# Narrow state-space matmuls set between the wide matmuls of a tape tile, LRU gates four quarters apart, and the samples' attention steps moved (eight cores of a Trainium2 chip)

## The chip, the cores and the metric

The program runs on all 8 cores of one Trainium2 chip at once, each core on its own part of the batch. The time is that of the device in microseconds (us), of the slowest core. The engines are named as in the profile: PE (TensorE matmuls) and PEld (its weight loads), DVE (VectorE), ACT (ScalarE), POOL (GpSimd) and SP (SyncE, which here only issues DMAs); "SPq" and "DVEq" are the instruction queues of SP and DVE.

## The reference: one decoder layer

One layer of a hybrid decoder is run on a prompt of 1024 tokens and on 8 samples of 4 tokens each, with the same weights:

```python
h = rms_norm(x); P = h @ w_in              # columns: rglru x | s5 u | q | k | v | 3 gates
# A: width-4 causal convolution, gates r and i (block-diagonal), a = exp(-8 softplus(-L) r), scan
# B: S5: 32 groups x 16 channels, 64 complex states a group, scan, Re(C s) + D u, gelu, GLU
# C: dilated window attention, 12 heads x 64, windows (128,1), (512,4), (2048,16)
merged = sum_i sigmoid(gate_i) * (branch_i @ w_proj_i)
x += rms_norm(merged @ w_out);  x += rms_norm(relu(rms_norm(x) @ mlp_w1)^2 @ mlp_w2)
```

All in float32 with float32 inputs.

## The kernel before, and what sets the order of its work

Each core holds a "tape" of 1028 columns: the prompt up to the end of the core's own 128 tokens (zeros in front), and the 4 tokens of its sample. It computes u, the recurrent input, k and v for the whole tape, and everything else (q, gates, projections, MLP) for its own 132 columns alone.

**The tape.** 22 tape tiles of 128 features. A tile is 8 steps of k with 9 wide matmuls each: high and low parts of the operands in fp32r (`w_hi` x `xg_hi`, `w_hi` x `xg_lo`, `w_lo` x `xg_hi`), each for three pieces of 344, 344 and 340 columns. Two k steps, 18 wide matmuls, are a quarter of a tile. The two tiles in flight use PSUM banks 0 to 2 and 3 to 5 in turn; banks 6 and 7 belong to the state-space steps. DVE makes `w_lo` of the next tile (L1102), scales the last tile out of PSUM (L1276, L1278), and does the arithmetic of the branches; ACT makes `w_hi` (L752).

**The order.** There is no scheduler. A Python list, `PROG`, is walked by each engine's program in the same order, and each engine emits its own part of every item. `_at(tick, ...)` puts a side step behind the tape quarter number `tick` (4 times the tile plus the quarter). The state-space (S5) branch goes in six chunks c, four quarters apart: the state step of chunk c stands at tick t = 34 + 4c. Its steps on PE are all in plain float32, in which one matmul is two records of the trace:
- `turn` (L1669): transposes of an input table, to banks 6 and 7;
- `taps` (L1682, L1686): 64x16 and 16x16 blocks of weights; ACT then copies the result into `kpad` (L892), and SP spreads `kpad` into the table `toep` by 8 DMAs (L613);
- `states` (L1700): 128x64 weights over 129 columns; it reads `uch`, which SP fetches by 8 DMAs (`u_load`, L558) once the output step of chunk c-2 has let go of that buffer. DVE then does the scan (`s5_states`);
- `out` (L1715 with `toep`, L1719 with the states): 128x128 and 64x128 weights over 17 columns; ACT reads the result into `yg` (L897).

After them come the RG-LRU steps for six tiles m: `conv` and `scan` on DVE, `gate_r` and `gate_i` on PE (L1732, L1733) into the bank set of the tile that is not being computed, tanh and exp on ACT, `gated` on DVE and `root` on ACT. `gate_r` of tile m stands at tick 64 + 5m, and 89 is behind the tape.

**Behind the tape** 30 "own" products of 132 columns follow (q and gates; two of them to a head pair's step), and between them the attention of six head pairs w (`scores`, L1808 and L1811; `pT`, L1836; `vT`, L1823 to L1827; `pv`, L1847 and L1851) and the attention of the sample (`s_scores` L1874, `s_probs` L1883, `s_values` L1895, `s_out` L1904), which shares the same PSUM banks. Then the projections, the output product and the MLP.

Of the kernel before, what the change touches and what calls it, by code (L numbers as in the profile page):

```python
# [22 lines left out]
P = 128  # L23
# [148 lines left out]
VCOLS = C + 1  # L172
NL = T + CW - 1 + TS
# [52 lines left out]
_late(EARLY - 3, "lru_end", "h_parts")  # L226
_late(EARLY - 1, "far")
# [4 lines left out]
for _w in range(HP):  # L232
    _e = ATT_E + ATT_STEP * _w
    if _w + 1 < HP:
# [5 lines left out]
    _late(_e + 1, *{0: ["s_probs"], 1: ["s_values"], 2: ["s_out"]}.get(_w, []))  # L240
# [38 lines left out]
def hybrid_layer(nc, t):  # L279
    v, s, pe, gp = nc.vector, nc.scalar, nc.tensor, nc.gpsimd  # L280
    with ExitStack() as ctx:
# [250 lines left out]
        def _(sy):  # L532
# [63 lines left out]
            for item in PROG:  # L596
# [10 lines left out]
                elif name == "taps":  # L607
# [6 lines left out]
                elif name == "out" and n + 2 < S5_N:  # L614
# [3 lines left out]
                elif name == "pv":  # L618
                    if n:

                        sy.wait_ge(sa_pv, 1)
                        weight(I_GLU + RAW + n - 1)
# [118 lines left out]
        def _(act):  # L741
# [129 lines left out]
            for item in PROG:  # L871
# [14 lines left out]
                elif name == "taps":  # L886
# [4 lines left out]
                    for j in range(nj):  # L891
                        mm = s.activation(kpad[:, 2 * j:2 * j + 2, 7 * GC:], ps[32 * j:32 * j + GC, 6:8, 0:P], ACT.Copy)  # L892
                    mm.then_inc(s5_kpad, 1)
                elif name == "out":
# [105 lines left out]
        def _(dve):  # L1000
# [496 lines left out]
            for item in PROG:  # L1497
# [27 lines left out]
                elif name == "s_new":  # L1525
# [94 lines left out]
        def _(te):  # L1620
# [11 lines left out]
            def tape_k(n, k):  # L1632

                b = n % 2
                for part, (w, x) in enumerate(((w_hi, xg_hi), (w_hi, xg_lo), (w_lo, xg_hi))):
                    for q, piece in enumerate(PIECES):
                        mm = pe.matmul(set_piece(b, q), w[:, b, k], x[:, k, piece], start=(k == 0 and part == 0), stop=(k == KD - 1 and part == 2))  # L1637
                return mm
# [66 lines left out]
            def outputs(c):  # L1705
# [15 lines left out]
                mm.then_inc(s5_out, 1)  # L1721
# [361 lines left out]
```

## Time and profile before

| | us |
|---|---|
| median of 3 runs (lowest, highest) | 719.54 (717.74, 725.0) |
| the profiled execution: its own time | 726.73 |
| its span on the slowest core (core 2) | 724.6 |
| spans of the other cores | 707.7 to 718.7 |
| PE busy (share of the span) | 633.9 (87%) |
| DVE, ACT, POOL busy | 495.6 (68%), 298.1 (41%), 42.4 (6%) |

The rows further down are all of core 2. A row of the timeline gives the start, the time from the first start to the last end of the instructions merged in it, engine, line, operation, what it writes and reads, the weight block for a matmul (rows*columns), the shape, the count, and in brackets how long the engine was idle before it and what ended that. The ends of matmuls are modelled, so the pace is read from the starts of rows that follow each other.

### The profile page before, as it was taken

What the parts mean: (1) busy time and instruction counts of PE and PEld (TensorE: products, weight loads), DVE (VectorE), ACT (ScalarE), POOL (GpSimd) and SP (SyncE); (2) the same over time, 40 slices, a digit from 0 to 9 for tenths busy, and PEclk for the clock granted to TensorE, in tenths of its full rate; (3) what the DMA queues carried; (4) which work ended last, traced back from release to release, by engine and by line L of the source; (5) the groups of instructions that cost most, each with busy time, mean ns of one, the idle gap of its engine ahead of it and who ended that gap; (6) DMA issues with size and microseconds to landing.
All of it is one profiled execution on the core that took longest, in us unless ns stands there. A gap on an engine that the chain in (4) does not pass through costs nothing.

```text
span 724.6 us, 12153 instructions; the slowest of 8 cores (707.7 to 724.6 us)
## 1 busy us (share of the span) xinstructions
PE 633.9 (87%) x4816; PEld 576.3 (80%) x4816; DVE 495.6 (68%) x1017; ACT 298.1 (41%) x512; POOL 42.4 (6%) x64
## 2 busy tenths in 40 slices
PE   3798899697999998978896697999999879997995
PEld 3698899596989996867886556578999879887995
DVE  2977999899789616677686834234534579998773
ACT  4731001021111203856577443135621576776761
POOL 0000000000000030111103311111000000000000
PEclk9999899897999999998999896968999998886887
DMA  8604355312333363544349814343596879889820
GB/s 238 226 0 95 111 87 163 81 24 81 71 94 90 105 163 123 139 138 139 90 157 294 300 54 142 102 143 135 178 301 186 268 284 321 266 266 302 294 93 30
DMA packets 47351, 115.44 MB, mean 159 GB/s; under 512 B 10896, under 2 KB 20432, under 8 KB 47296
## 3 DMA queue, kind: packets, MB, share of 16 engines
q1 hardware_dynamic: 42816, 98.55, 44.3%
q0 software_dynamic: 4480, 16.12, 7.3%
q8 instruction: 38, 0.62, 0.4%
q14 instruction: 17, 0.14, 0.1%
HBM read 99.72 MB, written 12.84 MB: 155 GB/s over the span
## 4 chain that ended last, share of the span: by engine, by line
PE 48%; DVE 29%; issue 9%; ACT 7%; DMA 5%; SPq 1%; DVEq 0%; POOL 0%; ACTq 0%; POOLq 0%
PE ps L1637 16%; PE ps L1790 7%; PE ps L1766 6%; PE ps L1795 4%; DVE xc L1010 3%; PE ps L1851 2%; DMA x_raw<-in_x 2%; DVE w_lo L1102 2%; DVE xc L1393 2%; PE ps L1874 2%; PE ps L1895 1%; DVE w L1102 1%; DVE sums L1439 1%; DVE ext_lo L1102 1%; PE ps L1847 1%
## 5 line engine op out<-in xcount | busy, mean ns | idle before, releaser
L1637 PE MATMUL ps<-xg_hi,w_hi 128*128 128x344 f32 x528 | 122.0, 341 | 29.6 <-DVE w_lo L1102 19.6
L1637 PEld LDWEIGHTS ps<-xg_hi,w_hi 128*128 128x128 f32 x528 | 92.0, 200 | 33.4 <-DVE w_lo L1102 20.4
L1637 PE MATMUL ps<-xg_lo,w_hi 128*128 128x344 f32 x528 | 118.3, 335 | 0.0
L1637 PE MATMUL ps<-xg_hi,w_lo 128*128 128x344 f32 x528 | 115.7, 329 | 0.0
L1637 PEld LDWEIGHTS ps<-xg_lo,w_hi 128*128 128x128 f32 x528 | 94.7, 201 | 0.0
L1637 PEld LDWEIGHTS ps<-xg_hi,w_lo 128*128 128x128 f32 x528 | 93.1, 198 | 0.0
L752 ACT ACTIVATE w_hi<-w_raw 128x1024 fp32r<-128x1024 f32 x45 | 47.2, 1052 | 75.4 <-PE ps L1637 58.9
L1439 DVE TENSOR_REDUCE sums<-ps 128x132 f32<-128x264 f32 x64 | 27.5, 430 | 35.4 <-PE ps L1795 35.2
L1790 PE MATMUL ps<-h_hl,w_hi 128*128 128x264 f32 x200 | 34.5, 322 | 2.8 <-DVE w L1102 2.8
L1102 DVE TENSOR_TENSOR w<-w_raw,w_hi 128x1024 bf16<-128x1024 f32 x23 | 29.8, 1298 | 10.3 <-ACT w_hi L752 10.3
L1790 PEld LDWEIGHTS ps<-h_hl,w_hi 128*128 128x128 f32 x200 | 29.5, 217 | 4.3 <-issue 4.1
L897 ACT ACTIVATE yg<-ps 128x102 f32<-128x102 f32 (+1 forms) x6 | 1.5, 249 | 74.9 <-PE ps L1719 74.9
L1102 DVE TENSOR_TENSOR w_lo<-w_raw,w_hi 128x1024 fp32r<-128x1024 f32 x22 | 26.8, 1219 | 7.7 <-ACT w_hi L752 7.7
L1790 PE MATMUL ps<-hid_hl,ext_hi 128*128 128x264 f32 x176 | 31.3, 330 | 0.0
L1790 PEld LDWEIGHTS ps<-hid_hl,ext_hi 128*128 128x128 f32 x176 | 27.1, 230 | 0.2
L1102 DVE TENSOR_TENSOR ext_lo<-w_raw,ext_hi 128x1024 bf16<-128x1024 f32 x18 | 21.9, 1222 | 7.6 <-ACT ext_hi L752 7.3
L1102 DVE TENSOR_TENSOR ext_lo<-raw_h,ext_hi 128x1024 bf16<-128x1024 f32 x21 | 25.3, 1220 | 1.5 <-ACT ext_hi L752 1.4
L1790 PE MATMUL ps<-h_hl,ext_hi 128*128 128x264 f32 x144 | 24.2, 318 | 0.0
L752 ACT ACTIVATE ext_hi<-raw_h 128x1024 fp32r<-128x1024 f32 x21 | 21.9, 1051 | 4.9 <-PE ps L1795 3.5
L1010 DVE SCALAR_TENSOR_TENSOR xc<-lx,lru_par,xc 128x1031 f32<-128x1031 f32 x18 | 23.3, 1294 | 0.6
L1276 DVE TENSOR_TENSOR stage<-ps,rstd 128x688 f32<-128x688 f32 x18 | 15.7, 874 | 11.6 <-PE ps L1637 9.1
L664 POOL DMA_DIRECT2D lx<-out_keep x6 | 3.5, 588 | 342.3 <-DVEq L1516 265.3
(335 smaller groups left out, 1225.8 us busy)
## 6 DMA issues: line engine op xcount, KB each, us to landing
w_raw<-in_w SPq DMA_DIRECT2D x86, 512.0 KB, 5.3
raw_h<-in_w SPq DMA_DIRECT2D x35, 512.0 KB, 5.4
out_keep<-stage SPq DMA_DIRECT2D x18, 514.0 KB, 4.6
x_raw<-in_x SPq DMA_DIRECT2D x8, 514.0 KB, 10.9
raw_s<-in_w SPq DMA_DIRECT2D x7, 512.0 KB, 5.8
lx<-out_keep POOLq DMA_DIRECT2D x6, 512.0 KB, 5.2
stage<-out_keep POOLq DMA_DIRECT2D x6, 512.0 KB, 7.1
kv<-out_keep POOLq DMA_DIRECT2D x6, 512.0 KB, 4.8
```

What stands on the lines that cost most here:

```text
L752: s.activation(flat(parts_of(i)[0])[:, 0:cols], raw(i)[:, 0:cols], ACT.Copy).then_inc(w_half, 1)
L1010: step(v.scalar_tensor_tensor(out=out, in0=a, scalar=x, in1=b, op0=op, op1=op2))
L1102: v.tensor_tensor(lo, raw(i)[:, 0:cols], hi.bitcast(F32), ALU.subtract).then_inc(low_weight, 1)
L1276: v.tensor_tensor(row[:, 0:688].rearrange("p (b n) -> p b n", b=2), ps[:, 3 * b:3 * b + 2, 0:344], rstd[:, 0:688].rearrange("p (b n) -> p ...
L1393: step(v.tensor_tensor_scan(out=x[:], data0=a[:], data1=b[:], initial=0.0, op0=ALU.mult, op1=ALU.add))
L1439: v.tensor_reduce(sums[:, e % SUMS], got, AXIS.X, ALU.add).then_inc(own_sum, 1)
L1637: mm = pe.matmul(set_piece(b, q), w[:, b, k], x[:, k, piece], start=(k == 0 and part == 0), stop=(k == KD - 1 and part == 2))
L1766: mm = pe.matmul(ps[:, BANK[e], 0:M], w[:, w0 + k], WHOLE[kind][:, k], start=(k == 0), stop=(k == kts - 1))
L1790: pe.matmul(ps[:, BANK[e], 0:2 * M], w_h[:, w0 + k], hl[:, KD * x + k].rearrange("p a n -> p (a n)"), start=(x == 0 and k == 0), stop=False)
L1795: mm = pe.matmul(ps[:, BANK[e], 0:M], w_l[:, w0 + k], whole[:, KD * x + k], start=False, stop=(x == len(parts) - 1 and k == kts - 1))
L1851: mm = pe.matmul(out[:, cols], vn[0:k, 4 * c + x, rows], pt[0:k, a, P * (2 + c) + RQ * x:P * (2 + c) + RQ * x + RQ], start=False, stop=(c ...
L1874: mm = pe.matmul(ps[0:HQ, bank, cols], sq48[:, h], rhs, start=(h == 0), stop=(h == HP - 1))
```

## The change

1. **Outputs and taps between wide matmuls.** `taps` and `outputs` become generators; `tape` runs one of their pieces after each wide matmul from the fourth of a quarter on. A piece is two matmuls of `toep`, two of the states, or three (in the last chunks two) of the taps. The output step of chunk c-2 and the taps of chunk c are handed to the same quarter, number t - 2. The taps write to columns 384 to 511 of banks 6 and 7, so that both can be in flight.
2. **What reads them** becomes items of its own behind that quarter: `taps_kept` (ACT's copy into `kpad`, and SP's 8 DMAs of `toep`) and then `out_kept` (ACT's `yg`, and SP's `u_load` of the chunk t belongs to). `turn` moves from t - 3 to t - 1.
3. **Gates.** `gate_r` stands at ticks 64, 69, 73, 77, 81, 85 in place of 64, 69, 74, 79, 84, 89, with the steps that hang on it.
4. **Samples.** `s_probs`, `s_values` and `s_out` move from behind an own product, between `pT` and `vT`, to ahead of the next pair's `scores`, one own product later; their spread of q (`q_spread`, on DVE) moves three own products ahead; SP's loads of `raw_e`, which wait for `s_values`, start one pair later.

```diff
 for _c in range(S5_N):
     _t = S5_TICK + S5_STEP * _c
-    _at(_t - 3, "turn", _c)
-    _at(_t - 2, "taps", _c)
+    if _c >= 2:
+        _at(_t - 3, "out", _c - 2)
+    _at(_t - 3, "taps", _c)
+    _at(_t - 2, "taps_kept", _c)
+    if _c >= 2:
+        _at(_t - 2, "out_kept", _c - 2)
+    _at(_t - 1, "turn", _c)
     _at(_t, "states", _c)
-    _at(_t + S5_STEP + 1, "out", _c)
...
-LRU_TICK, LRU_STEP = _t + 4, 5
-for _m in range(T_XA):
-    _t = LRU_TICK + LRU_STEP * _m
+GATE_TICKS = [_t + 4 + x for x in (0, 5, 9, 13, 17, 21)]
+for _m, _t in enumerate(GATE_TICKS):
...
+    _late(_e, *{1: ["s_probs"], 2: ["s_values"], 3: ["s_out"]}.get(_w, []))
     if _w + 1 < HP:
         _late(_e, ("scores", _w + 1))
...
-    _late(_e + 1, *{0: ["s_probs"], 1: ["s_values"], 2: ["s_out"]}.get(_w, []))
...
-            def tape(n, part):
+            def tape(n, part, beside):
...
+                small = (None for steps in beside for _ in steps)
                 for k in (2 * part, 2 * part + 1):
...
+                    for x, (w, xg) in enumerate(((w_hi, xg_hi), (w_hi, xg_lo), (w_lo, xg_hi))):
+                        for q, piece in enumerate(PIECES):
+                            mm = pe.matmul(set_piece(b, q), w[:, b, k], xg[:, k, piece], start=(k == 0 and x == 0),
+                                           stop=(k == KD - 1 and x == 2))
...
+                            if k % 2 or x:
+                                next(small, None)
+                for _ in small:
+                    pass
```

**On PE, from the end of tape tile 9 (tick 39) on**, before: the output step of chunk 0, the turn of chunk 2, the next tile's first quarter, the taps of chunk 2.

```order
L1637 MATMUL ps<-xg_hi,w_lo 128x344 x2
L1637 MATMUL ps<-xg_hi,w_lo 128x340
L1715 MATMUL ps<-uch,toep 128x17 [waits s5_v_read,s5_st,toep_in0]
L1715 MATMUL ps<-uch,toep 128x17 x5
L1719 MATMUL ps<-st,rx 128x17 x12
L1669 MATMUL ps<-ident,wt 128x128 [waits s5_y,s5_wt]
...
L1637 MATMUL ps<-xg_hi,w_hi 128x344 [waits scaled,low_weight]
...
L1682 MATMUL ps<-rx,bb 16x128 [waits s5_wtt,s5_rx]
L1682 MATMUL ps<-rx,bb 16x128 x11
L1686 MATMUL ps<-diag,ident 16x16 x6
```

And now (line numbers of the changed kernel: L1656 the wide matmuls, L1734 and L1739 the output step, L1697 and L1702 the taps):

```order
L1656 MATMUL ps<-xg_hi,w_hi 128x344 [waits scaled,low_weight]
...
L1656 MATMUL ps<-xg_lo,w_hi 128x344
L1734 MATMUL ps<-uch,toep 128x17 [waits s5_v_read,s5_st,toep_in0]
L1734 MATMUL ps<-uch,toep 128x17
L1656 MATMUL ps<-xg_lo,w_hi 128x344
L1734 MATMUL ps<-uch,toep 128x17 x2
...
L1656 MATMUL ps<-xg_hi,w_lo 128x344
L1739 MATMUL ps<-st,rx 128x17 x2
...
L1697 MATMUL ps<-rx,bb 16x128 [waits s5_rx]
...
L1702 MATMUL ps<-diag,ident 16x16 x3
```

What were three blocks is now 15 pieces (9 of the output step, 6 of the taps), each with one wide matmul ahead of it; the turn has moved behind the following quarter.

**On SP, at the same place**, before (`uch` is fetched first, and `toep` spread a quarter later):

```order
L546 DMA out_keep<-stage 128x1028 [waits scaled]
L558 DMA uch<-tmp_u_d 16x6x128 [waits s5_out]
L558 DMA uch<-tmp_u_d 16x6x128 x7
L539 DMA w_raw<-in_w 128x1024 [waits low_weight]
L613 DMA toep<-kpad 16x6x128 [waits s5_out,s5_kpad]
L613 DMA toep<-kpad 16x6x128 x7
```

And now:

```order
L548 DMA w_raw<-in_w 128x1024 [waits low_weight]
L622 DMA toep<-kpad 16x6x128 [waits s5_out,s5_kpad]
L622 DMA toep<-kpad 16x6x128 x7
L567 DMA uch<-tmp_u_d 16x6x128 [waits s5_out]
L567 DMA uch<-tmp_u_d 16x6x128 x7
L555 DMA out_keep<-stage 128x1028 [waits scaled]
```

The 8 DMAs of `uch` now stand behind the 8 of `toep`, which wait for the taps (`s5_kpad`).

**On PE, in the attention, behind `pT` of the first pair**, before:

```order
L1795 MATMUL ps<-h_54,w_81 128x132 x8
L1883 MATMUL ps<-ident,sms 128x48 [waits at_pt,sa_p]
L1883 MATMUL ps<-ident,sms 128x48 x6
L1883 MATMUL ps<-ident,sms 4x48
L1823 MATMUL ps<-ident,stage 128x128 [waits at_vn,sa_pt,at_in1]
```

And now (L1817 the end of an own product, L1845 `vT`, L1905 `s_probs`, L1830 and L1833 `scores`, L1858 `pT`):

```order
L1817 MATMUL ps<-h_54,w_81 128x132 x8
L1905 MATMUL ps<-ident,sms 128x48 [waits at_vn,sa_p]
L1905 MATMUL ps<-ident,sms 128x48 x6
L1905 MATMUL ps<-ident,sms 4x48
L1830 MATMUL ps<-kv_118,q_sb 128x256 [waits at_far,at_max,q_kept,at_in0]
L1830 MATMUL ps<-kv_118,q_sb 128x256 [waits at_max]
L1833 MATMUL ps<-far_k,q_sb 32x192 x8
L1858 MATMUL ps<-ident,sm 128x128 [waits sa_pt,at_pn]
```

The wait for ACT's read of the sample's probabilities (`sa_pt`) has moved from the matmul right behind them to one that has `scores` ahead of it. `s_values` and `s_out` have moved in the same way.

## Rows read from the trace of the kernel before

**Rows 1.** Busy time by stage: window, us, each engine (instructions), PEclk, DMA share, GB/s.

```profile
122.00:262.30 140.30, 127.11 (x1069) 120.34 (x1067) 112.97 (x248) 22.43 (x38) 0.00 (x0) 0.91 0.32 86
...
410.00:515.00 105.00, 94.96 (x727) 70.73 (x728) 41.91 (x94) 39.26 (x83) 13.85 (x13) 0.82 0.39 129
```

**Rows 2.** Timeline of PE: outputs of chunk 0, states of 2, outputs of 1, states of 5.

```profile
167.66 2.67 PE L1715 MATMUL ps<-uch,toep 128*128 128x17 f32 x12 [4.47 <-DVEq L1350]
...
185.76 1.54 PE L1700 MATMUL ps<-uch,wtt 128*64 128x129 f32 x24
...
190.66 1.48 PE L1715 MATMUL ps<-uch,toep 128*128 128x17 f32 x12 [0.34 <-DVEq L1350]
...
243.12 1.10 PE L1700 MATMUL ps<-uch,wtt 128*64 128x129 f32 x16
```

**Rows 3.** Timeline of PE around the output step of chunk 4.

```profile
246.61 0.63 PE L1637 MATMUL ps<-xg_hi,w_lo 128*128 128x344 f32 x3
247.08 0.96 PE L1715 MATMUL ps<-uch,toep 128*128 128x17 f32 x8
247.97 1.07 PE L1719 MATMUL ps<-st,rx 64*128 64x17 f32 x16
...
249.55 0.64 PE L1637 MATMUL ps<-xg_lo,w_hi 128*128 128x344 f32 x3
```

**Rows 4.** Timeline of PE around the taps of chunk 3.

```profile
198.62 0.62 PE L1637 MATMUL ps<-xg_hi,w_lo 128*128 128x344 f32 x3
199.17 0.64 PE L1682 MATMUL ps<-rx,bb 64*16 64x128 f32 x24
...
200.53 0.64 PE L1637 MATMUL ps<-xg_lo,w_hi 128*128 128x344 f32 x3
```

**Rows 5.** Timeline of ACT and SPq, copy and DMAs of chunk 3, `uch` of chunk 4.

```profile
200.07 1.15 ACT L892 ACTIVATE kpad<-ps 16x256 f32<-16x256 f32 x3 [3.39 <-PE ps L1686]
...
201.25 5.11 SPq L613 DMA_DIRECT2D toep<-kpad  x8
...
213.68 3.62 SPq L558 DMA_DIRECT2D uch<-tmp_u_d  x8
```

**Rows 6.** From the answer on the tile uch.

```profile
DMA to landing us min/median/max: 1.8/2.3/5.5
```

**Rows 7.** Timeline of PE, states of chunk 0 and what follows it.

```profile
141.32 2.85 PE L1700 MATMUL ps<-uch,wtt 128*64 128x129 f32 x24 [6.24 <-issue]
...
148.43 0.82 PE L1669 MATMUL ps<-ident,wt 128*128 128x128 f32 x6
```

**Rows 8.** Timeline of PE and DVE, LRU part: a gate; first step of two scans.

```profile
298.43 1.09 PE L1732 MATMUL ps<-xc,lru_w 64*64 64x512 f32 x8
...
300.06 1.23 DVE L1010 SCALAR_TENSOR_TENSOR lb<-la,lb 128x1031 f32<-128x1031 f32 x1
...
319.27 1.23 DVE L1010 SCALAR_TENSOR_TENSOR lb<-la,lb 128x1031 f32<-128x1031 f32 x1 [3.49 <-ACT lb L919]
```

**Rows 9.** Timeline of PE, attention of the prompt and of the samples.

```profile
417.04 10.80 PE L1874 MATMUL ps<-kc,sq 128*48 128x512 f32 x24 [3.20 <-DVE mx L1408]
...
432.55 1.09 PE L1836 MATMUL ps<-ident,sm 128*128 128x128 f32 x8
...
439.61 1.10 PE L1823 MATMUL ps<-ident,stage 128*128 128x128 f32 x4 [3.29 <-issue]
...
454.35 4.72 PE L1895 MATMUL ps<-vc,pts 128*48 128x384 f32 x14
...
485.26 1.09 PE L1847 MATMUL ps<-pt,vn 128*64 128x128 f32 x4 [1.66 <-DVEq L1562]
...
495.64 1.09 PE L1836 MATMUL ps<-ident,sm 128*128 128x128 f32 x8
...
505.28 1.09 PE L1836 MATMUL ps<-ident,sm 128*128 128x128 f32 x8
...
513.80 1.06 PE L1836 MATMUL ps<-ident,sm 128*128 128x128 f32 x8
```

More of the change, by code:

```diff
@@ L172 @@
 VCOLS = C + 1
+TAPS_AT = 512 - P
 NL = T + CW - 1 + TS
@@ L606, in _ @@
                         store(n)
-                elif name == "taps":
+                elif name == "taps_kept":
                     sy.wait_ge(s5_kpad, n + 1)
@@ L613, in _ @@
                         sy.dma_start(toep[tau * GC:(tau + 1) * GC, n % 2, 0:2 * nj], kpad[:, 0:2 * nj, off:off + P]).then_inc(toep_in[n % 2], 16)
-                elif name == "out" and n + 2 < S5_N:
+                elif name == "out_kept" and n + 2 < S5_N:
                     u_load(n + 2)
@@ L618, in _ @@
                 elif name == "pv":
-                    if n:
+                    if n > 1:
                         sy.wait_ge(sa_pv, 1)
-                        weight(I_GLU + RAW + n - 1)
+                        for x in range(n - 2, RAW_E if n == HP - 1 else n - 1):
+                            weight(I_GLU + RAW + x)
                 elif name == "late_loads":
@@ L891, in _ @@
                     for j in range(nj):
[L892 removed]
+                        mm = s.activation(kpad[:, 2 * j:2 * j + 2, 7 * GC:], ps[32 * j:32 * j + GC, 6:8, TAPS_AT:TAPS_AT + P], ACT.Copy)
                     mm.then_inc(s5_kpad, 1)
[L894 removed]
+                elif name == "out_kept":
                     j0, nj = S5_JS[n]
@@ L1630, in read_by @@
                     reader[bank] = (sem, value)
-            def tape_k(n, k):
+            def tape(n, part, beside):
                 b = n % 2
[L1635 to L1638, printed above, removed]
-            def tape(n, part):
                 if part == 0:
                     parts_made(te, n)
-                    for bank in range(3 * (n % 2), 3 * (n % 2) + 3):
+                    for bank in range(3 * b, 3 * b + 3):
                         free(bank)
+                small = (None for steps in beside for _ in steps)
                 for k in (2 * part, 2 * part + 1):
@@ L1676, in taps @@
                 te.wait_ge(s5_rx, c + 1)
-                for bank in (6, 7):
-                    free(bank)
+                if c < 2:
+                    free(6)
+                    free(7)
                 for part in range(2):
@@ L1720, in outputs @@
                                            st[rows, c % 2, part, j, VCOLS - OC:VCOLS], start=False, stop=(part == 1 and j == nj - 1))
-                mm.then_inc(s5_out, 1)
+                        if j == nj - 1 and part == 1:
+                            mm.then_inc(s5_out, 1)
+                        yield
                 read_by((6, 7), s5_y, c + 1)
@@ L1923, in total @@
                 mm.then_inc(done, 1)
-            SIDE_STEPS = {"turn": turn, "taps": taps, "states": states, "out": outputs, "scores": att_scores, "vT": att_values,
+            SIDE_STEPS = {"turn": turn, "states": states, "scores": att_scores, "vT": att_values,
                           "pT": att_turn, "pv": att_out}
@@ L1931, in _ @@
                 if name == "tile":
-                    tape(n, item[2])
+                    tape(n, item[2], beside)
+                    beside = []
+                elif name == "out":
+                    beside.append(outputs(n))
+                elif name == "taps":
+                    beside.append(taps(n))
                 elif name in ("gate_r", "gate_i"):
```

30 lines of the change are left out of this document (20 added, 10 removed).

## The prediction, made before the changed kernel had run

> **What bounds the kernel now.** I read the spans of the cores, then the busy time by stage, then PE's timeline with its waits, and only there DVE, ACT and SP. PE is the bound almost everywhere. In the state-space stretch (122 to 262 us) it is busy for 127.11 of 140.30 us, DVE for 112.97 [rows 1]. DVE is ahead of it or level: once tile 10 has begun, DVE waits for PE's state steps. So a microsecond of PE's order counts there. In the attention (410 to 515 us) PE is busy for 94.96 of 105 us, DVE for 41.91 and ACT for 39.26, but at a mean granted clock of 0.82 [rows 1]: a good third of the stretch at 1.2 GHz. The reader should see there that PE's busy time is not work alone. I sum for core 2, whose span is 724.6 us, the execution's own time 726.73; the median of the runs is 719.54, one percent less, so I add the sum to the median.
>
> **Outputs and taps between wide matmuls: the price on PE.** Wide matmuls come every 0.157 us (from the starts of rows of three each, 0.47 apart). The output step of chunk 4 takes, from the start of the last three wide ones to that of the second three behind it, 249.55 - 246.61 = 2.94 us; less 0.94 for six wide ones, 2.00 [rows 3]. Its `toep` part is (247.97 - 247.08)/8 = 0.11 us a record, for 17 columns, one record after the other; the states part has 16 records in 1.0 us, which go two at a time, 0.11 a pair [rows 3]. So 1.78 us is work and 0.2 us is paid at the borders. The taps of chunk 3 cost 200.53 - 198.62 - 0.94 = 0.97 us [rows 4], with 24 records going six at a time over both halves of the array (0.57 us with a border), then the small diagonal block: 4 x 0.11 and about 0.1 of work, so 0.4 for its borders, one of them inside. To leave wide matmuls for other blocks of weights and come back costs 0.2 to 0.4 us; I take 0.28 a piece.
>
> The Trainium skill (TensorEngine Tiling, Key Properties) says that a change of tiling mode drains TensorE. By it each piece with 64-row blocks between two wide matmuls pays, and the trace agrees.
>
> The changed order makes this trip not once a step but once a piece. `toep` pieces keep the full array: 4 x 0.11, as now. A states piece is 0.22 + 0.28 = 0.50, six of them with three columns of groups (four with two). A taps piece has only one half of the array, so its records go three at a time, 0.22 + 0.28 = 0.50, four of them; two diagonal pieces at about 0.33. The output step comes to 3 x 0.45 + 6 x 0.50 = 4.4 us, against some 2.85 in one block; the taps to 2.7, against 0.97. A shared quarter takes 2.84 + 4.4 + 2.7 = 9.9 us, 3.3 more than its parts do now. The lower bound is nothing more than now (the pieces hide what the blocks don't), the upper one twice that, at 1.2 GHz.
>
> **What is queued behind it on SP.** This is the larger term. States of chunk c need `uch`, 8 DMAs of SP. Now they are issued right after the output step, a quarter and a turn before the taps' own DMAs. In the changed order they stand behind the 8 DMAs of `toep`, and those wait for the taps and ACT's copy. From the end of the shared quarter: 0.2 to ACT, copy 1.15, then `toep` 5.11 us of issue, `uch` 3.62 [rows 5], and 2.3 from the last issue (0.4 before the end) to its landing [rows 6]: 0.2 + 1.15 + 5.11 + 3.2 + 2.3 = 12.0 us. PE has two quarters and the turn to do in it, 2 x 2.84 and six transposes of 0.11, 6.3. So it waits 5.7 us ahead of `states`, in each of chunks 2 to 5, where it waits for nothing now. Behind the waiting matmuls is the whole tape, and DVE's scan waits for the same matmuls.
>
> Cycle from states to states: states and the quarter behind it, 4.6 (185.76 to the outputs at 190.66 less the 0.34 waited [rows 2]), the shared quarter 9.9, then 12.0: 26.4 us. Now it is (243.12 - 185.76)/3 = 19.1 [rows 2]. Three cycles: +21.9. Ahead of them, the first: DVE lets go of the banks at 167.4 (the outputs at 167.66 wait for it [rows 2]), and that is DVE's own chain and stays; then 9.4 (without the three wide ones already done) and 12.0 give 188.8 against 185.76: +3.0. The last two output steps, +0.9 each: +1.8. Taps of chunks 0 and 1 are hidden by PE's waits of 6.24 and 4.47 us for DVE [rows 7, 2]. At full clock: **+27 us**.
>
> Then the clock. After 6.24 us without work, the states of chunk 0 and a quarter took 148.43 - 141.32 = 7.1 us, at 1.2 GHz at first [rows 7], against 4.6: +2.6. A wait of 5.7 us four times: +10. The stretch has a mean clock of 0.91 now [rows 1], some 25 us at 1.2 GHz, which cost 12; those behind narrow blocks, a quarter of it, may go: -3. State-space stretch: **+34**, between +12 (pieces free, no drops) and +55 (the shared quarters at 1.2 GHz).
>
> **Gates.** PE waits at present for tanh of the gate before, where a gate falls into a tile's last quarter. A gate matmul is 1.09 us [rows 8], some 1.45 with its tail and borders; with four quarters PE's share is 4 x 2.84 + 2.9 = 14.3 us a step. But DVE and ACT go round in 319.27 - 300.06 = 19.2 us a scan: scan, convolution, the tile's scaling, gating, and then the wait of 3.49 for ACT's root [rows 8], and the order of these on DVE stays. So PE, now at five quarters with 17 us, runs into this loop at every step; the scans come 0 to 3 us sooner, but the tape ends some 10 us later, with all gates done, where now the last two and some own products around them still follow: 7 of the 10 come back. Net +3, between -3 and +8, and the earlier q spread, off DVE's way to the wait of 3.20 us [rows 9], gives back 2: **+1**.
>
> **Samples' steps.** Now three steps are followed at once by a matmul that needs what they wrote read: 3.29 and 1.66 us [rows 9], and two shorter waits, 7 in all. After the move, a `scores` and more lie between; ACT or DVE reads in about 1 us, `scores` alone is a little more. With the waits the clock goes too, I think: from 495.64 on, without waits, head pairs take 505.28 - 495.64 = 9.64 and the last 8.52 us [rows 9], at full clock though the same narrow matmuls are among them. From `pT` of pair 0 to that of pair 5 is 513.80 - 432.55 = 81.25 us now. Clean: 4 x 9.64 + 8.52, and the sample's steps, two of 4.72 [rows 9] and about 3 for their small rest: 59.5. That is -22. I take **-19**, since the first of them may start at the low clock; bounds -7 (waits alone) and -23.
>
> Sum: 34 + 1 - 19 = +16 us, so 719.5 + 16 = **736 us**.
>
> **The rivals.**
> *A: the narrow pieces hide.* If loads of weights for a piece run under the wide matmul ahead and its own few columns cost nothing, the shared quarter stays near 3 us. For it: a `toep` record is all load, 0.11 us for 17 columns. Against it: that is also what the wide matmul behind must then wait for, and the borders of 0.2 to 0.35 [rows 3, 4]. The cycle would be 4.6 + 3 + 12.0 = 19.6, as now; with a drop after each wait +10, the first chunk -4, less 3: about +3, with attention -19 and gates +1: 704 us. It decides for faster if the shared quarter takes under 5.5 us or so. The Trainium skill (TensorE: Matmul & The Clock Gate, Part 2) says that PE pulls a weight load ahead of running matmuls when it goes to the background buffer; by it this would be the outcome. Only one load is ahead at a time in the rows, whatever the block.
> *B: the wait for `uch` is not there or short,* because SP issues or lands faster than now; then PE's own 3.3 us a cycle remain: 4 x 3.3 + 2, less 3 for drops: +12, and 719.5 + 12 + 1 - 19 = 714. Against it, the issue times of [rows 5], which are the queue's own and show no wait.
> *C: shared quarters at 1.2 GHz.* They have one wide matmul in 0.6 us. Four quarters with 5 more each: +20, 756 us.
> *D: attention gains only its waits,* 7 us, as the clock falls in its narrow blocks anyway: 736 + 12 = 748 us.
>
> **How the numbers follow.** Forecast (725 to 745) 0.50; A 0.13; B 0.15; C 0.12; D 0.10. One percent, 7 us, is about what a measurement tells from no change. Faster (under 712.3): A and a quarter of B, 0.16. Within 1% (to 726.7): the rest of B and the low edge of the forecast, 0.16. Slower: 0.68. The range leaves out half of A and half of C: 708 to 754.
>
> **What the changed profile would show.** `toep` and `uch` back to back on SP, 9 us; PE idle by 5 to 6 us ahead of states in chunks 2 to 5, released by a DMA; shared quarters of 9 to 10 us; state steps 26 us or more apart. Scans 19 us apart, and tape matmuls waiting for ACT behind gates. In the attention no PE wait behind the samples' steps, clock near 1, and 58 to 65 us from first to last `pT`. I would be wrong above all if the shared quarter is short, or if PE does not wait for `uch`.

## The result, and the profile after

The changed kernel is slower by 6%: the ratio of its time to that of the kernel before is 1.062, with a 95% interval of 1.048 to 1.077. On 719.5 us that is 764 us, where 736 was forecast with a range up to 754. Its runs took 760.8 to 792.5 us, median 771.1. (In two of the four, and in some runs of most experiments, one die was disturbed; a ratio leaves such runs out, so it can lie below the ratio of the medians, and of e1 two runs are left, too few for one.) The profiled execution took 760.79 us; its slowest core is core 3.

Busy time by stage of core 3, cut at the states of chunk 0 and of chunk 5, at the end of the tape, and at the first and last `pT`; then two shared quarters. Columns as in [rows 1].

```profile
140.79:291.60 150.81, 128.64 (x798) 103.84 (x798) 84.14 (x193) 17.64 (x30) 0.00 (x0) 0.74 0.22 50
291.60:440.30 148.70, 131.13 (x777) 114.20 (x778) 92.72 (x123) 74.47 (x90) 19.79 (x35) 0.90 0.43 120
440.30:494.50 54.20, 43.29 (x304) 33.94 (x302) 25.91 (x50) 22.59 (x49) 11.50 (x15) 0.84 0.70 220
494.50:554.90 60.40, 59.84 (x590) 47.20 (x583) 30.47 (x64) 31.30 (x67) 10.97 (x10) 1.00 0.51 164
169.10:182.50 13.40, 13.40 (x76) 8.19 (x76) 10.34 (x23) 1.03 (x3) 0.00 (x0) 0.50 0.00 0
...
201.70:214.00 12.30, 12.30 (x89) 7.50 (x87) 9.95 (x25) 0.73 (x2) 0.00 (x0) 0.70 0.00 1
```

The same cut of the kernel before, core 2:

```profile
141.32:243.12 101.80, 94.84 (x799) 89.08 (x799) 83.63 (x190) 18.35 (x31) 0.00 (x0) 0.89 0.28 71
243.12:374.90 131.78, 118.22 (x759) 106.94 (x759) 87.33 (x119) 62.48 (x76) 19.34 (x34) 0.95 0.46 135
374.90:432.55 57.65, 44.34 (x324) 32.51 (x322) 34.05 (x59) 32.60 (x62) 11.95 (x16) 0.91 0.68 213
432.55:513.80 81.25, 74.41 (x590) 59.24 (x583) 30.30 (x64) 31.61 (x67) 10.95 (x10) 0.79 0.39 130
```

Read the first rows together. The count of matmul records is the same to one (798 and 799). PE idles for 22.2 us (150.81 - 128.64) against 7.0, and its busy time has grown by 34 us. Most of that growth isn't work: the mean granted clock fell from 0.89 to 0.74. The first shared quarter shows it pure from 169.10 on: PE is busy for all of 13.40 us, at 0.50, which is 1.2 GHz. This fall stands behind a wait of 2.65 us for DVE; the one in the second shared quarter has no wait near it. In the attention the reverse: 81.25 us at 0.79 have become 60.40 us at 1.00.

PE's timeline of core 3: the output step and taps of the first shared quarter, the wait ahead of states of chunk 2, and the second shared quarter, which begins at full clock [answers to rows 2, 3 and 4].

```profile
167.12 0.59 PE L1734 MATMUL ps<-uch,toep 128*128 128x17 f32 x4 [2.65 <-DVEq L1360]
...
170.22 0.61 PE L1739 MATMUL ps<-st,rx 64*128 64x17 f32 x4
170.77 0.65 PE L1656 MATMUL ps<-xg_hi,w_lo 128*128 128x340 f32 x1
171.35 0.61 PE L1739 MATMUL ps<-st,rx 64*128 64x17 f32 x4
...
181.14 0.25 PE L1702 MATMUL ps<-diag,ident 16*16 16x16 f32 x6
181.32 1.23 PE L1656 MATMUL ps<-xg_hi,w_hi 128*128 128x344 f32 x3
...
194.01 2.85 PE L1719 MATMUL ps<-uch,wtt 128*64 128x129 f32 x24 [3.96 <-issue]
...
201.08 0.64 PE L1656 MATMUL ps<-xg_hi,w_hi 128*128 128x344 f32 x3
...
201.71 0.51 PE L1734 MATMUL ps<-uch,toep 128*128 128x17 f32 x4
...
202.31 0.51 PE L1734 MATMUL ps<-uch,toep 128*128 128x17 f32 x4
...
203.61 0.40 PE L1739 MATMUL ps<-st,rx 64*128 64x17 f32 x4
...
204.29 0.40 PE L1739 MATMUL ps<-st,rx 64*128 64x17 f32 x4
...
206.34 0.40 PE L1739 MATMUL ps<-st,rx 64*128 64x17 f32 x4
...
207.25 0.61 PE L1739 MATMUL ps<-st,rx 64*128 64x17 f32 x4
...
213.84 1.23 PE L1656 MATMUL ps<-xg_hi,w_hi 128*128 128x344 f32 x3
...
228.27 1.13 PE L1719 MATMUL ps<-uch,wtt 128*64 128x129 f32 x8 [6.51 <-issue]
```

The second shared quarter takes 12.8 us (213.84 - 201.08). A `toep` piece with its wide matmul takes 0.60 us at full clock (202.31 - 201.71), a states piece 0.68 (204.29 - 203.61). From 206.6 on the clock is at 1.2 GHz and the pitch is 1.13 (171.35 - 170.22 in the first quarter), though PE had waited for nothing since 194.0.

SP's queue ahead of the wait at 194.01 [answers to rows 5]: `uch` is behind `toep` and ends at 191.97, 2.0 us before the states.

```profile
182.62 5.45 SPq L622 DMA_DIRECT2D toep<-kpad  x8
188.11 3.86 SPq L567 DMA_DIRECT2D uch<-tmp_u_d  x8
```

PE's waits on core 3 from 135 to 440 us: line, releaser, us in total, times, longest.

```profile
PE ps L1719 <- issue: 23.9, 5, 6.5
PE ps L1754 <- ACT la L810: 14.1, 4, 6.1
PE ps L1754 <- DVE stage L1288: 3.4, 1, 3.4
PE ps L1734 <- DVEq L1360: 2.6, 1, 2.6
```

Four of the five waits ahead of states are those for `uch`, 3.96, 6.51, 3.64 and 5.46 us; the fifth is the old one of chunk 0 [rows 7]. The 14.1 us are gates (L1754), four times.

DVE's first step of two scans that follow each other [answers to rows 8], 19.2 us apart as before:

```profile
374.34 1.23 DVE L1020 SCALAR_TENSOR_TENSOR lb<-la,lb 128x1031 f32<-128x1031 f32 x1 [3.50 <-ACT lb L929]
393.56 1.23 DVE L1020 SCALAR_TENSOR_TENSOR lb<-la,lb 128x1031 f32<-128x1031 f32 x1 [3.50 <-ACT lb L929]
```

And PE in the attention [answers to rows 9]: `vT` waits 0.56 us in place of 3.29, `s_probs` and `s_out` wait for nothing.

```profile
494.48 1.09 PE L1858 MATMUL ps<-ident,sm 128*128 128x128 f32 x8
497.58 0.72 PE L1845 MATMUL ps<-ident,stage 128*128 128x128 f32 x4 [0.56 <-issue]
...
503.73 0.62 PE L1905 MATMUL ps<-ident,sms 48*128 48x48 f32 x7
...
534.31 1.39 PE L1926 MATMUL ps<-tsel,sms 48*128 48x4 f32 x11
```

### The profile page after: what moved, and what is told of

It is laid out like the page before. It is cut to its first block, busy times and chain, and to the rows that moved or that the text cites. A ratio compares the mean times of both kernels' runs of the same rounds, so it can differ in the third digit from the quotient of the medians.

```text
span 758.8 us, 12148 instructions; the slowest of 8 cores (743.3 to 758.8 us)
## 1 busy us (share of the span) xinstructions
PE 652.7 (86%) x4816; PEld 574.0 (76%) x4816; DVE 493.0 (65%) x1017; ACT 298.8 (39%) x512; POOL 42.5 (6%) x64
## 4 chain that ended last, share of the span: by engine, by line
PE 51%; DVE 25%; issue 10%; DMA 7%; ACT 5%; SPq 1%; POOL 0%; DVEq 0%; ACTq 0%; POOLq 0%
PE ps L1656 19%; PE ps L1788 7%; PE ps L1812 7%; PE ps L1817 3%; DVE xc L1020 3%; DMA w_raw<-in_w 2%; DVE w_lo L1112 2%; PE ps L1719 2%; PE ps L1739 2%; PE ps L1873 2%; DMA x_raw<-in_x 2%; PE ps L1917 1%; DVE sums L1449 1%; DVE ext_lo L1112 1%; PE ps L1697 1%
## 5 line engine op out<-in xcount | busy, mean ns | idle before, releaser
L1656 PE MATMUL ps<-xg_hi,w_hi 128*128 128x344 f32 x528 | 131.5, 359 | 24.5 <-DVE w_lo L1112 20.0
L1656 PE MATMUL ps<-xg_lo,w_hi 128*128 128x344 f32 x528 | 129.7, 350 | 0.0
L1656 PE MATMUL ps<-xg_hi,w_lo 128*128 128x344 f32 x528 | 128.8, 347 | 0.0
L1656 PEld LDWEIGHTS ps<-xg_hi,w_hi 128*128 128x128 f32 x528 | 97.8, 212 | 29.0 <-DVE w_lo L1112 20.9
L1656 PEld LDWEIGHTS ps<-xg_lo,w_hi 128*128 128x128 f32 x528 | 99.3, 209 | 4.3 <-issue 4.1
L1656 PEld LDWEIGHTS ps<-xg_hi,w_lo 128*128 128x128 f32 x528 | 97.1, 205 | 4.7 <-issue 4.1
L1449 DVE TENSOR_REDUCE sums<-ps 128x132 f32<-128x264 f32 x64 | 27.4, 429 | 26.5 <-PE ps L1817 26.4
L1112 DVE TENSOR_TENSOR w<-w_raw,w_hi 128x1024 bf16<-128x1024 f32 x23 | 28.3, 1232 | 18.6 <-ACT w_hi L762 18.5
L1048 DVE TENSOR_TENSOR t<-ph,ps 128x384 f32<-128x384 f32 (+1 forms) x18 | 8.6, 508 | 46.8 <-PE ps L1719 46.6
L1719 PE MATMUL ps<-uch,wtt 128*64 128x129 f32 x128 | 14.1, 398 | 23.9 <-issue 23.9
L1719 PEld LDWEIGHTS ps<-uch,wtt 128*64 128x64 f32 x128 | 11.9, 208 | 25.4 <-issue 25.4
L1754 PE MATMUL ps<-xc,lru_w 64*64 64x512 f32 x96 | 15.9, 733 | 17.5 <-ACT la L810 14.1
L1286 DVE TENSOR_TENSOR stage<-ps,rstd 128x688 f32<-128x688 f32 x18 | 15.7, 875 | 19.8 <-PE ps L1656 17.2
L902 ACT ACTIVATE kpad<-ps 16x256 f32<-16x256 f32 x16 | 6.0, 375 | 56.9 <-PE ps L1702 56.8
L1788 PE MATMUL ps<-h_own,w_raw 128*128 128x132 f32 x128 | 18.3, 312 | 9.0 <-DMA w_raw<-in_w 9.0
L1112 DVE TENSOR_TENSOR ext_lo<-w_raw,ext_hi 128x1024 bf16<-128x1024 f32 x18 | 21.9, 1220 | 6.0 <-ACT ext_hi L762 6.0
```

What stands on the lines that cost most here:

```text
L1112: v.tensor_tensor(lo, raw(i)[:, 0:cols], hi.bitcast(F32), ALU.subtract).then_inc(low_weight, 1)
L1286: v.tensor_tensor(row[:, 0:688].rearrange("p (b n) -> p b n", b=2), ps[:, 3 * b:3 * b + 2, 0:344], rstd[:, 0:688].rearrange("p (b n) -> p ...
L1449: v.tensor_reduce(sums[:, e % SUMS], got, AXIS.X, ALU.add).then_inc(own_sum, 1)
L1656: mm = pe.matmul(set_piece(b, q), w[:, b, k], xg[:, k, piece], start=(k == 0 and x == 0), stop=(k == KD - 1 and x == 2))
L1719: mm = pe.matmul(ps[rows, 6 + part, VCOLS * j:VCOLS * (j + 1)], wtt[:, part, j, rows], uch[:, c % 2, 2 * j + a, 0:VCOLS], start=True, stop ...
L1754: pe.matmul(ps[halves[a ^ q], 3 * b + q, :], lru_w[rows, m, cols], xc[m % 2][rows, 512 * q:512 * q + 512], start=True, stop=True)
```

## The experiments

Cores differ by some 10 us in a run, since the clock falls at other moments on each. So the table has means over the eight cores, read from the start of the same steps and from the granted clock of each core. A cell is the length of the stretch / of it at 1.2 GHz / PE without an instruction (gaps over 0.3 us). "Work" is the length less the idle time, and less half of the time at 1.2 GHz that is not idle: an estimate of what the same matmuls take at full clock, somewhat low for rows of pieces if their pitch grows by less than 2 at 1.2 GHz.

| | ratio to before | states 0 to states 5 | work | states 5 to end of tape | to first pT | first to last pT |
|---|---|---|---|---|---|---|
| before | 1 | 101.8 / 23.3 / 7.6 | 83.6 | 129.9 / 14.5 / 11.4 | 57.6 | 77.6 |
| changed | 1.062 | 148.1 / 75.6 / 19.4 | 94.1 | 148.4 / 31.7 / 17.5 | 51.5 | 60.4 |
| e1 blocks | (722.9 us) | 119.2 / 35.3 / 23.3 | 82.0 | 140.0 / 23.5 / 14.3 | 51.8 | 60.4 |
| e2 uch first | 1.024 | 125.8 / 58.7 / 2.1 | 94.4 | 146.3 / 27.7 / 17.0 | 51.5 | 60.4 |
| e3 both | 0.968 | 93.3 / 14.5 / 2.9 | 83.1 | 138.7 / 18.8 / 15.6 | 53.1 | 60.4 |
| e4 samples alone | 0.971 | 101.6 / 22.9 / 7.6 | 83.7 | 130.6 / 16.2 / 11.5 | 55.8 | 60.4 |
| e5 gates alone | 1.013 | 102.6 / 25.4 / 7.6 | 83.4 | 140.7 / 21.8 / 15.9 | 56.2 | 76.1 |
| e6 e3, old gates | 0.963 | 92.7 / 12.3 / 3.1 | 83.5 | 130.6 / 15.8 / 11.6 | 55.2 | 60.4 |
| e7 e2, taps whole | 1.009 | 112.0 / 42.3 / 4.1 | 87.3 | 143.7 / 23.9 / 16.7 | 51.5 | 60.4 |
| e8 e2, outputs whole | 1.005 | 113.4 / 42.5 / 2.5 | 89.7 | 143.1 / 24.3 / 17.7 | 52.9 | 60.4 |
| e9 two quarters | 1.026 | 126.3 / 39.6 / 9.7 | 98.4 | 144.0 / 23.0 / 16.6 | 53.4 | 60.4 |
| e10 e6, turn back | 0.972 | 100.7 / 22.2 / 7.7 | 82.5 | 129.5 / 14.1 / 11.3 | 55.4 | 60.4 |
| e11 e6, gate_i late | 0.979 | 93.7 / 15.9 / 2.7 | 83.0 | 135.4 / 18.3 / 14.7 | 60.3 | 60.4 |
| e12 e7, spaced | 0.998 | 106.2 / 26.6 / 4.8 | 89.0 | 144.1 / 21.3 / 18.2 | 52.4 | 60.4 |

Behind the last `pT` all of them take 204 to 205 us. The profiled execution of before takes 209 there, since six of its cores were granted 0.81 in stretches of it; those 5 us belong to no change.

**e1 to e3: pieces or queue?**

```diff
# e1, and in e3
-                            if k % 2 or x:
-                                next(small, None)
# e2, and in e3 (SP)
                 elif name == "taps_kept":
+                    if n >= 2:
+                        u_load(n)
                     sy.wait_ge(s5_kpad, n + 1)
...
-                elif name == "out_kept" and n + 2 < S5_N:
-                    u_load(n + 2)
```

> The changed kernel with the output step and the taps no longer between the wide matmuls but in a row at the end of the same quarter; SP's order as changed (toep ahead of uch). Theory P (the pieces cost most, because the shared quarters run at 1.2 GHz): shared quarters of some 6 us in place of 15, cycle of states 34 to 25 us, so five shared quarters give back 35 to 40 us: 733 us, with the wait ahead of states still there and longer (5 to 6 us). Theory Q (the queue of SP costs most): the shared quarter shrinks but the wait stays and the cycle keeps to 30 us: 755 us.

> The changed kernel with one thing undone: SP issues the 8 DMAs of uch ahead of the 8 of toep. Theory Q: four waits of 4 to 6 us ahead of states go, and with them the slow clock behind each: 771 - 4 x 7 = 743 us. Theory P: the waits go (under 1 us ahead of states), but PE then comes to the next shared quarter sooner and spends its time at 1.2 GHz there: 755 to 760 us.

> Both undone: output step and taps in a row at the end of the quarter, and uch ahead of toep on SP; gates and samples' steps as changed. If P and Q together are the whole loss of the state-space stretch, the cycle of states is back at 19 to 20 us and the state-space stretch as long as before the change; then 719.5 - 18 (samples' steps) + 1 to 15 (gates) = 703 to 717 us. If something else of parts 1 and 2 costs (the place of the turn, the later outputs), it stays above 720 us.

e1 took 720.9 and 724.9 us (the table has their mean), e2 1.024 (interval 1.016 to 1.031), about 737 us, e3 0.968 (0.962 to 0.973), 697.8 us. Neither theory alone is right. With blocks, the queue order is worth 119.2 - 93.3 = 25.9 us; with pieces 22.3. The pieces cost 32.5 us with `uch` first and 28.9 with it last. e3 is below what was expected, 8.5 us shorter from states to states than before the change. The stage rows of the slowest cores tell the two losses apart, columns as above. e1, core 3:

```profile
140.30:265.00 124.70, 99.27 (x798) 94.04 (x798) 84.13 (x193) 17.66 (x30) 0.00 (x0) 0.80 0.26 61
```

e2, core 3:

```profile
141.30:265.60 124.30, 121.65 (x798) 97.41 (x798) 84.15 (x193) 17.64 (x30) 0.00 (x0) 0.78 0.24 59
```

e3, core 7:

```profile
140.90:233.60 92.70, 89.41 (x799) 84.60 (x800) 82.62 (x185) 17.64 (x30) 0.00 (x0) 0.93 0.34 78
```

e1 and e2 are equally long there. e1 idles for 25.4 us (its waits ahead of states are 25.7, four of them, the longest 8.0), e2 for 2.7. e2 has a PE that is hardly idle, and the lower clock of the two. In PE's timeline of e3, core 7, a shared quarter's narrow work is one row after the other:

```profile
206.30 1.41 PE L1732 MATMUL ps<-uch,toep 128*128 128x17 f32 x12
207.64 1.52 PE L1737 MATMUL ps<-st,rx 64*128 64x17 f32 x24
209.08 0.63 PE L1695 MATMUL ps<-rx,bb 64*16 64x128 f32 x16
209.64 0.27 PE L1700 MATMUL ps<-diag,ident 16*16 16x16 f32 x8
209.84 0.73 PE L1656 MATMUL ps<-xg_hi,w_hi 128*128 128x344 f32 x3
```

3.54 us (209.84 - 206.30), against some 7 for the same work in pieces at full clock: 3 x 0.44 and 6 x 0.52 for the output step (the pitches above, less a wide matmul of 0.157) and, by the forecast's sizes, 2.7 for the taps.

**e4 and e5: parts 4 and 3 alone**, each on the kernel before.

```diff
# e4; the earlier q_spread and the later raw_e as in the changed kernel
...
+    _late(_e, *{1: ["s_probs"], 2: ["s_values"], 3: ["s_out"]}.get(_w, []))
     if _w + 1 < HP:
         _late(_e, ("scores", _w + 1))
...
-    _late(_e + 1, *{0: ["s_probs"], 1: ["s_values"], 2: ["s_out"]}.get(_w, []))
# e5
-LRU_TICK, LRU_STEP = _t + 4, 5
-for _m in range(T_XA):
-    _t = LRU_TICK + LRU_STEP * _m
+GATE_TICKS = [_t + 4 + x for x in (0, 5, 9, 13, 17, 21)]
+for _m, _t in enumerate(GATE_TICKS):
```

> The kernel before with part 4 alone (the samples' steps ahead of the next pair's scores, the earlier q_spread, the later raw_e loads). As forecast: 19 us less, 700.5 us, and 58 to 65 us from the first pT to the last. Rival: the waits are made up for elsewhere and only 7 us come back, 712 us. In the run of the changed kernel that stretch was 60 us, which speaks for the first.

> The kernel before with part 3 alone (gate_r at ticks 64, 69, 73, 77, 81, 85). As forecast: +1 us, between -3 and +8: 720.5 us; the stretch from the last states to the end of the tape grows by about 10 us and most comes back between the tape and the first pT. Rival, from the runs so far (with blocks that stretch is 8 us longer than before the change and the next 3 us shorter): +5 us, 725 us.

e4: 699.5 us, 0.971 (0.966 to 0.976). The attention takes 60.4 us on every core, as in the changed kernel, without a microsecond at 1.2 GHz (25.6 before) and with 0.5 us idle (6.8). Of the 17.2 us, 6.3 are waits and some 11.6 the clock outside them ((25.6 - 2.3)/2, since 2.3 us of the waits were at 1.2 GHz too). e5: 728.1 us, 1.013 (1.004 to 1.023), some +9.5 us (by the interval +3 to +16): more than either expectation. The stretch to the end of the tape is 10.8 us longer, of which 4.5 idle, 4.0 clock (half of what was added at 1.2 GHz outside the idle time) and 2.4 work, that of the two gates that are now ahead of it; only 1.4 come back by the first `pT`. PE's waits of e5, core 3, from 246 to 443 us:

```profile
PE ps L1731 <- ACT la L799: 14.1, 4, 6.1
```

The gates wait for ACT's tanh for 14.1 us, as in the changed kernel. Before, on core 2 from 243 to 433 us, it was 4.5 at gates and 5.2 at the tape matmuls behind them.

**e6: e3 with the old gate ticks.**

> e3 (output step and taps in a row at the end of one quarter, uch ahead of toep, samples' steps as changed) with the gates back at ticks 64, 69, 74, 79, 84, 89. If the gates four quarters apart cost 5 us there, 693 us; if they cost nothing and the longer stretch behind the last states comes from the last two output steps, 698 us as e3.

690.5 us, 0.963 (0.956 to 0.970): the fastest of all. Against e3 the last stretches give back 8.1 and take 2.1, so the gates cost 6 to 7 us here too. Its stages on core 3:

```profile
141.10:233.70 92.60, 89.44 (x798) 83.90 (x798) 82.53 (x185) 17.65 (x30) 0.00 (x0) 0.93 0.41 77
233.70:366.10 132.40, 120.83 (x759) 108.42 (x759) 88.29 (x124) 63.96 (x77) 19.27 (x34) 0.92 0.51 135
```

**e7 and e8: which pieces?** Both are e2, with the yields inside one step taken out.

```diff
# e7, in taps: one piece in place of six
                                       rx[...], start=(part == 0), stop=False)
-                        yield
...
-                    if a:
-                        mm.then_inc(s5_taps, 1)
-                    yield
+                mm.then_inc(s5_taps, 1)
+                yield
# e8, in outputs: one piece in place of nine, in the same way
```

> e2 (pieces between the wide matmuls, uch ahead of toep) with the taps of a chunk as one piece: ten trips a shared quarter in place of fifteen, and the taps' records six at a time again. From first to last states e2 takes 125.9 us and e3, without pieces, 93.3. If each trip costs the same, a third of the difference comes back: 115 us, total 738 us. If what costs is that the quarter as a whole runs at 1.2 GHz, the ten trips left keep it there: 118 to 122 us. If the taps' pieces are the dear ones (records three at a time), 108 us.

> e2 with the output step as one piece instead, taps still in six pieces: seven trips a shared quarter. If each trip costs the same, 93.3 + 7/15 x 32.6 = 108.5 us from first to last states, total 732 us; if the clock goes by how much of the quarter is narrow pieces, it should be granted full speed in some of these quarters, and the stretch takes about 103 us.

724.8 us, 1.009 (1.006 to 1.012), and 722.1 us, 1.005 (1.002 to 1.008). The stretch takes 112.0 and 113.4 us, less than the expectation for equal trips in the first, more in the second. By work, the taps in pieces cost 94.4 - 87.3 = 7.1 us and the outputs 94.4 - 89.7 = 4.7. The time at 1.2 GHz falls by 16 us in either case and stays 28 above e3. So ten of the fifteen pieces (e7), or seven (e8, where the output step is one of them), are enough to lose much of the clock.

**e9 and e12: is it the spacing?** e9 spreads the 15 pieces of e2 over two quarters; e12 puts two or three wide matmuls between the pieces of e7.

```diff
# e12; e9 has the same condition and carries the rest over to the next quarter
-                            if k % 2 or x:
+                            if (x + q) % 2:
                                 next(small, None)
# e9, items
-    _at(_t - 2, "taps_kept", _c)
+    _at(_t - 1, "taps_kept", _c)
...
```

> e2 (pieces between wide matmuls, uch ahead of toep) with the same 15 pieces spread over two quarters of the tape, one after every second wide matmul or so, in place of one after every wide matmul; what reads them stands a quarter later, directly ahead of the turn, which may wait 1 to 2 us for ACT's copy. Work at full clock is that of e2. Theory: the clock falls because pieces follow each other with only one wide matmul between. Then it holds here: from first to last states some 95 us of work, 8 idle and about 20 us at 1.2 GHz (10 us lost), 113 us against 125.9 for e2. Rival: any piece between wide matmuls brings the clock down for as long as the pieces go on, two quarters here: over 75 us at 1.2 GHz and 130 us or more.

> e7 (output step in nine pieces between wide matmuls, taps as one piece, uch ahead of toep) with two or three wide matmuls between pieces in place of one; eight pieces lie between wide matmuls, the last output piece and the taps in a row at the end of the same quarter. Nothing that reads them is moved, so no new wait as in e9. e7 takes 112.0 us from first to last states, 42.3 of it at 1.2 GHz (mean of the cores), e3 93.3 and 14.5. If the clock falls because pieces follow each other with one wide matmul between, most of this goes: about 100 us, with some 20 us at 1.2 GHz, total 709 us. If it falls with any pieces in the quarter, it stays at 110 to 112 us and 40 us at 1.2 GHz, total 722 us.

e9: 1.026 (1.019 to 1.033), 737 us, and 126.3 us in the stretch, as long as e2. The time at 1.2 GHz fell by a third, from 58.7 to 39.6, but 7.6 us of idle time came in: the turn waits for ACT (6.7 us on core 3). e9 alone doesn't decide. Three of its pairs of quarters on core 3 do show something:

```profile
169.60:197.00 27.40, 25.06 (x120) 18.35 (x119) 14.62 (x29) 3.48 (x6) 0.00 (x0) 0.50 0.22 48
203.50:223.00 19.50, 18.22 (x142) 14.17 (x143) 13.61 (x30) 2.34 (x6) 0.00 (x0) 0.91 0.32 75
224.00:247.00 23.00, 22.10 (x164) 17.61 (x163) 18.05 (x42) 2.67 (x5) 0.00 (x0) 1.00 0.21 47
```

The later pairs run with their pieces at or near full clock. The first, behind a wait of 3.3 us for DVE, stays at 1.2 GHz for all of 27.4 us although PE is busy for 25.06. e12 has hardly any new wait: 717.2 us, 0.998 (0.995 to 1.001); 106.2 us, 26.6 at 1.2 GHz against 42.3 in e7 and 14.5 in e3. Over half of what the clock lost is back; not all, so the expectation of 100 us was too good.

Cut at the states of each chunk, the eight cores say where the rest is (us at 1.2 GHz / PE idle, means):

| | states 1 to states 2 | states 2 to states 5 |
|---|---|---|
| before | 11.5 / 5.5 | 7.3 / 2.1 |
| e2 uch first | 19.2 / 2.1 | 35.0 / 0.0 |
| e3 both | 5.5 / 1.8 | 4.7 / 1.1 |
| e7 e2, taps whole | 16.2 / 4.1 | 21.3 / 0.0 |
| e9 two quarters | 26.5 / 5.4 | 9.4 / 4.3 |
| e12 e7, spaced | 19.2 / 4.7 | 3.4 / 0.1 |

From states 2 to states 5 PE waits for nothing in e2, and the pieces alone cost the clock; with two or three wide matmuls between them (e12) all of it is back, down to the time of e3. What e12 has left at 1.2 GHz lies between states 1 and 2, where on every core PE waits for DVE ahead of the first shared quarter. So pieces at this spacing don't bring the clock down, but behind a wait they keep it down. Two of e12's ten pieces stand in a row at the quarter's end, so it isn't spacing quite alone.

**e10 and e11: where e6's gain is, and the gates once more.**

```diff
# e10, on e6
-    _at(_t - 1, "turn", _c)
...
+    _at(_t - 3, "turn", _c)
# e11, on e6
-    _at(_t + 1, "gate_i", _m, (_t + 1) // 4)
+    _at(_t + 2, "gate_i", _m, (_t + 2) // 4)
```

> e6 (the fastest so far: blocks, uch ahead of toep, old gate ticks, samples' steps) with the turn of a chunk back ahead of its taps' quarter, at t - 3. From first to last states e6 takes 92.7 us against 101.8 before the change, with 4.5 us less idle and 11 us less at 1.2 GHz. If the place of the turn is what gave that back, 697 us and 99 to 102 us; if it is that the outputs and the taps now stand in one row a quarter later, behind DVE's work, nothing changes: 690.5 us and 93 us.

> e6 with each gate_i two quarters behind its gate_r in place of one. On the gates PE waits some 10 us for ACT's tanh of the gate before (3.3 us at one gate_i, the others where tiles begin). If these waits are PE's loss, 4 us come back: 686.5 us. If DVE and ACT's loop of 19 us a scan sets the pace whatever PE does, the wait only moves to the next tape tile: 690.5 us.

e10: 698.9 us, 0.972 (0.966 to 0.979), with 100.7 us, 7.7 idle and 22.2 at 1.2 GHz: the numbers of before. So the place of the turn gives e6 its 8 us there. PE's wait on core 5 of e10, 140 to 243 us, is DVE's reading of the state step's banks; two quarters later it is over:

```profile
PE ps L1681 <- DVEq L1361: 7.3, 4, 4.9
```

e11: 703.0 us, 0.979 (0.972 to 0.986), 12 us slower than e6, against both expectations. Its waits on core 0, 235 to 436 us:

```profile
PE ps L1753 <- DVE stage L1289: 11.6, 5, 5.6
PE ps L1811 <- DVE w L1113: 9.5, 2, 8.4
```

The wait for ACT is gone from the gates, but a gate a quarter later finds its bank set not yet scaled by DVE (`stage`), and the own products wait 9.5 us for DVE's weights: the wait has been moved round the loop and made longer. That the loop itself is longer I read from these rows; no further run tests it.

## Why the prediction was wrong

The direction was right, and so was the mechanism forecast as the largest, the queue of SP; the size was not: +45 us measured, +16 forecast. By terms, with the eight-core means:

**The price of a piece at full clock: right.** 0.60 and 0.68 us with a wide matmul of 0.157 are 0.44 and 0.52, where 0.45 and 0.50 were taken. The work in the table agrees roughly: 94.1 against 83.6 us, +10.5, and e2 has +10.8; forecast were four shared quarters with 3.3 more each, 13.2. That also disposes of rival A: nothing hides. The Trainium skill (TensorE: Matmul & The Clock Gate, Part 2) has PE pull a weight load to the background buffer ahead; a piece cost its full 0.44 to 0.52 us all the same. The Trainium skill (TensorEngine Tiling, Key Properties) has a change of tiling mode drain TensorE; a `toep` piece, which keeps the full array, pays nothing beyond its 4 x 0.11 us, and a states piece with 64 rows pays 0.30 beyond its 0.22: the trace agrees, though no run tells a drain from another price of 64-row blocks. Wrong is the prediction's aside that only one load is ahead whatever the block: counted in the trace of before on core 2, that holds for the 128x128 blocks, but ahead of a 64x16 block of the taps up to six loads have begun.

**The queue of SP: right.** `toep` and `uch` stand back to back, 9.3 us of issue; from the shared quarter's end to the states it is 12.7 us (194.01 - 181.32) for 12.0. The four waits on core 3 are 4.9 us on average, for 5.7. Undoing the order gave back 22 to 26 us. Of the time at 1.2 GHz e1 has 20.8 us more than e3, 7.4 of them inside its waits, so the clock share was 6.7 us; forecast were 10.

**The clock in the shared quarters: the step that failed.** The prediction counted 9.9 us a quarter, at full clock, and took 3 us off for drops that would go. The clock was low in these quarters with PE busy throughout (13.40 of 13.40 us). With pieces the time at 1.2 GHz is 44.2 us longer (e2 against e3), 22 us lost. In the changed kernel the clock took 24.0 us more than before, where the prediction had +10 - 3 = +7. Rival C had this with +20 us, and its chance of 0.12 was too low. The prediction gives no reason for full clock there. The nearest rows speak neither way: the last head pairs run at full clock with narrow matmuls among them [rows 9], and nothing in the kernel before stands between single wide ones. The attention's clock of 0.82 [rows 1] was no sign of it either, since it went with the waits (e4).

The same step mis-sized **the last two output steps**: +7.6 us (146.3 - 138.7, e2 and e3), of which 4.6 are clock; forecast +1.8.

So the states' stretch: work +10.5, idle +11.8 (19.4 - 7.6), clock +24.0 (half of the 48.0 us added at 1.2 GHz outside the idle time), together +46.3. Forecast for it were +32: 13.2 work, 11.7 waits (21.9 + 3.0 at full clock, less the work), 7 clock. Only the clock missed by much.

**The gates: the second that failed.** +9.5 us alone (e5), forecast +3, bounds -3 to +8 (the +1 has the q spread in it, which e5 leaves out). The loop of 19.2 us a scan and the tape's end 10 us later came as forecast. Wrong was "7 of the 10 come back": the 30 own products are all still behind the tape, and only two gates, some 2.4 us of work, have left it. The rest stayed: longer waits for ACT and the clock behind them, in a stretch where PE sets the end.

**The samples' steps: right.** -17.2 us for -19, and 60.4 us from first to last `pT` for 59.5. The clock did go with the waits, so rival D falls; e4 gives the same alone. The earlier q spread gave 1.8 (e4, to the first `pT`) for 2.

**Not seen:** the turn behind the shared quarter takes 8 us off (e6 against e10). In the changed kernel it is in the stretch above; what it is worth there, with pieces, no run tells.

The sum by columns of the table: 46.3 + 18.5 - 6.1 - 17.2 = +41.5, that is 761 us; the profiled execution took 760.8, the other run behind the ratio 769.8. Of the 18.5 us to the end of the tape, 7.6 are the output steps and 10.8 the gates; of the -6.1 ahead of the first `pT`, -1.4 the gates and -1.8 the q spread, and -2.9 is given to no part. Rival B, no wait for `uch`, is e2: it was 737, not 714, since the clock and the gates were missing there as well.

What stays open: what it is in a row of pieces that lowers the clock. Pieces with one wide matmul between do it without any wait (e2, states 2 to 5), with two or three they don't (e12), a wait ahead of them keeps it down either way, and fewer pieces cost less (e7, e8). Which property of the narrow matmuls counts, their rows, columns or changes of weights, no run separates, and a variant of e9 without the turn's wait wasn't run.

## What to carry to other kernels

Narrow matmuls put between wide ones pay twice: at each change of weight block, and in the clock of the wide ones around them, which a view of busy time doesn't show; gather them into one block at the end of a stretch (spread out, they cost no clock in e12 where PE doesn't wait, but still their weight blocks), and read busy time together with the granted clock. When an item with DMAs is moved past another on the same queue, look at what the later DMAs now wait behind: two lines of issue order were worth 22 to 26 us here. Part by part this change held one good piece in each of two parts (the turn a good deal behind the state step, the samples' steps apart from their readers), and a version with these two, the output step and the taps in one row (e6), is 3.7% faster than the kernel before.

## What the runs showed of the hardware that was not expected

PE busy without a gap for 13.40 us was granted 1.2 GHz the whole time. From one narrow piece to the next with one wide matmul between, the pitch is 0.68 us at full clock and 1.13 at 1.2 GHz, a ratio of 1.65, not 2: a part of it isn't the array's clock. And at twice the spacing the same kind of quarters ran at a clock of 1.00 on one occasion and 0.50 on another in the same execution (e9, core 3). All eight cores show that pattern: 24 to 31 us at 1.2 GHz between states 1 and 2, behind a wait for DVE, and 3 to 10 in the three cycles after it together.
